# Conformer depthwise convolution on TensorE: all 31 taps as products over four taps of 32 channels, from copies of the input

**Profile.** The page is one execution under the profiler, slowest core; times in us unless marked ns, Lnnn a source line. Parts: engine busy times, 40 slices in busy tenths (PEclk is TensorE's granted clock), DMA queues, the critical chain, the costliest instruction groups (busy, mean ns, idle before and its releaser), DMA issues.

```text
span 2037.2 us, 35550 instructions
## 1 busy us (share of the span) xinstructions
PE 1990.5 (98%) x13898; PEld 1833.6 (90%) x13898; DVE 1614.4 (79%) x2918; ACT 959.7 (47%) x1642; POOL 794.6 (39%) x502
## 2 busy tenths in 40 slices
PE   8999999999999999999999999999999999999998
PEld 7899999999889988887898899999998899888886
DVE  7868998777666678878699879987876666678885
ACT  5654453444443444445655654444444434444443
POOL 1005018777740064642110050088778500447410
PEclk9999999999999999999999999999999999999999
DMA  6584557676664567996322344566677645578972
GB/s 226 207 313 158 169 162 160 151 166 165 178 186 164 176 201 274 324 342 226 135 93 70 119 145 158 171 153 150 167 160 174 186 164 181 196 263 308 315 257 97
DMA packets 165911, 387.55 MB, mean 190 GB/s; under 512 B 55921, under 2 KB 78705, under 8 KB 163441
## 3 DMA queue, kind: packets, MB, share of 16 engines
q1 hardware_dynamic: 113712, 332.58, 48.4%
q0 software_dynamic: 49152, 33.75, 10.6%
q10 hardware_dynamic: 2880, 18.96, 2.3%
HBM read 361.67 MB, written 23.54 MB: 189 GB/s over the span
## 4 chain that ended last, share of the span: by engine, by line
PE 81%; DVE 14%; issue 2%; ACT 2%; DMA 2%; DVEq 0%; ACTq 0%; SPq 0%
PE ps L956 15%; PE ps L957 15%; PE ps L958 15%; PE ps L987 11%; PE ps L988 11%; PE ps L989 11%; DVE w_lo L1566 2%; PE ps L1050 2%; DVE work L1452 2%; DMA land<-stream_dram 1%; PE ps L1033 1%; ACT w_hi L646 1%; DVE hidden L1452 1%; DVE hidden L1587 1%; DVE hidden L1578 1%
## 5 line engine op out<-in xcount | busy, mean ns | idle before, releaser
L1566 DVE TENSOR_TENSOR w_lo<-land,w_hi 128x1024 fp32r<-128x1024 f32 x562 | 686.9, 1223 | 281.2 <-ACT w_hi L646 280.0
L956 PE MATMUL ps<-act_hi,w_hi 128*128 128x288 f32 x2688 | 810.5, 302 | 16.4 <-DVE act_lo L1292 5.9
L646 ACT CAST w_hi<-land 128x1024 fp32r<-128x1024 f32 x592 | 621.6, 1050 | 420.6 <-PE ps L989 308.1
L957 PE MATMUL ps<-act_hi,w_lo 128*128 128x288 f32 x2688 | 797.2, 297 | 0.0
L958 PE MATMUL ps<-act_lo,w_hi 128*128 128x288 f32 x2688 | 794.5, 296 | 0.0
L562 POOL DMA_INDIRECT gates_d<-rstd x256 | 464.8, 1816 | 320.5 <-DVE rstd L1725 195.7
L956 PEld LDWEIGHTS ps<-act_hi,w_hi 128*128 128x128 f32 x2688 | 508.0, 189 | 21.8 <-issue 8.8
L958 PEld LDWEIGHTS ps<-act_lo,w_hi 128*128 128x128 f32 x2688 | 510.0, 190 | 0.0
L957 PEld LDWEIGHTS ps<-act_hi,w_lo 128*128 128x128 f32 x2688 | 508.9, 189 | 0.9
L987 PE MATMUL ps<-w_hi,g_hi 128*128 128x512 f32 x1024 | 403.1, 394 | 5.1 <-DVE g_lo L1877 5.1
L988 PE MATMUL ps<-w_lo,g_hi 128*128 128x512 f32 x1024 | 399.7, 390 | 0.0
(11 more groups left out here) (227 smaller groups left out, 1489.0 us busy)
## 6 DMA issues: line engine op xcount, KB each, us to landing
land<-stream_dram SPq DMA_DIRECT2D x592, 512.0 KB
gates_d<-hidden ACTq DMA_DIRECT2D x16, 1024.0 KB, 5.9
work<-gates_d SPq DMA_DIRECT2D x96, 128.0 KB, 4.2
act_d<-smp_stage SPq DMA_DIRECT2D x64, 64.0 KB, 3.3
gates_d<-rstd POOLq DMA_INDIRECT x256
hidden<-stream_dram,smp_idx POOLq DMA_INDIRECT x128, 5.8
x<-x_dram SPq DMA_DIRECT2D x4, 288.0 KB, 5.3
y_t_dram<-hidden SPq DMA_DIRECT2D x8, 144.0 KB, 1.9
```

The costliest lines, as they stand in the source:

```text
L646: nc.scalar.copy(w_hi[:, m, :], land[:, n % LANDS, :]).then_inc(w_hi_ready, 1)
L956: nc.tensor.matmul(out, w_hi[:, slot, wsl], hi, start=start, stop=False)
L957: nc.tensor.matmul(out, w_lo[:, slot, wsl], hi, start=False, stop=False)
L1566: V.tensor_tensor(w_lo[:, k, :], land[:, n % LANDS, :], w_hi[:, k, :].bitcast(F32), ALU.subtract).then_inc(lo_by_dve, 1)
```

**Starting point.**

- time, median of 3 runs: 2039.41 us (2038.99 to 2042.01)
- the profiled execution: its own time: 2039.13 us
- its span in the trace: 2037.2 us
- TensorE busy over the span: 1990.5 us (98%)
- VectorE busy: 1614.4 us (79%)
- ScalarE busy: 959.7 us (47%)
- GpSimd busy: 794.6 us (39%)
- mean DMA rate: 190 GB/s

**Reference program.**

```python
def causal_depthwise(x_ext, w, b):
    c = x_ext.shape[-1]
    y = lax.conv_general_dilated(
        x_ext, w[:, None, :].astype(x_ext.dtype), window_strides=(1,), padding='VALID',
        dimension_numbers=('NWC', 'WIO', 'NWC'), feature_group_count=c)
    return y + b.astype(x_ext.dtype)

def conformer_mixer(xn, conv_buf, w_pw1, b_pw1, dw_w, dw_b, ln_g, ln_b, w_pw2, b_pw2):
    p = xn @ w_pw1 + b_pw1
    z = p[..., :D_CONV] * jax.nn.sigmoid(p[..., D_CONV:])
    z_ext = jnp.concatenate([conv_buf.astype(z.dtype), z], axis=1)
    c = causal_depthwise(z_ext, dw_w, dw_b)          # 31 taps per channel
    c = jax.nn.silu(layernorm(c, ln_g, ln_b))
    y = c @ w_pw2 + b_pw2
    return y, z_ext[:, -(CONF_CONV_W - 1):]
```

**Patch.** No diagonal matrices and no taps on ScalarE or VectorE for the prompt. For each chunk, sixteen DMAs copy `z_ext` from SBUF to SBUF into `z_rep`: for each of four groups of 32 channels (side s), the four groups of 32 partitions hold those channels shifted by 0, 1, 2 and 3 tokens. A product then contracts over 128 partitions (four taps of 32 channels) and writes 32 partitions of PSUM; eight sets of four taps (31 and one of zeros) and four sides make 32 fp32 products of 256 columns a chunk. Their weights (128 x 32, a diagonal per tap) are made on VectorE for each chunk by one broadcast product of the selection matrix `smp_sel` and of `tap_rep`, which sixteen DMAs load once, near the end of layer 0. ScalarE adds the bias as it moves the sum from PSUM to `cv`. TensorE does a chunk's taps one slab later in its order than before; the last chunk's stand between the column sums of chunks 3 and 4. All copies and slabs are issued by SyncE.

```diff
-TAPS = (14, 14, 14, 14, 14, 14, 14, 22)
+SIDE = 32
+SIDES = P // SIDE
+TAP_SETS = -(-CF_W // SIDES)
+ZREP, ZROWS = TP + SIDES * (TAP_SETS - 1), TP + CF_W - 1
-CENTRE_AT = {5: (0, 1, 2), 6: (3, 4, 5, 6), 7: (7,)}
+CENTRE_AT = {5: (0, 1, 2), 6: (3,), 7: (4, 5, 6, 7)}
...
@@ SyncE, ahead of the slab's own DMA and behind it
+                for c in range(CH):
+                    if n == SLABS + IN0 + 2 * c + 7:
+                        sp.wait_ge(glu_ready, c + 1)
+                        if c >= 2:
+                            sp.wait_ge(taps_done, c - 1)
+                        for t in range(SIDES):
+                            wide = min(ZREP, ZROWS - t)
+                            for s in range(SIDES):
+                                sp.dma_start(z_rep[c % 2][SIDE * t:SIDE * t + SIDE, s, 0:wide],
+                                             z_ext[SIDE * s:SIDE * s + SIDE, c, t:t + wide]
+                                             ).then_inc(z_landed[c % 2], 16)
                 sp.dma_start(land[:, n % LANDS, :], stream[place]).then_inc(landed[n % LANDS], 16)
+                if n == BLOCK_START[2] + 8:
+                    sp.wait_ge(g_lo_ready, VISITS.index(BLOCK_START[2]) + 1)
+                    taps = cols_d[:, COLS["cf_dw_w"]:COLS["cf_dw_w"] + CF_W * CH].rearrange("p (k c) -> p k c", c=CH)
+                    for t in range(SIDES):
+                        for s in range(SIDES):
+                            sp.dma_start(tap_rep[SIDE * t:SIDE * t + SIDE, 0:len(range(t, CF_W, SIDES)), s, :],
+                                         taps[SIDE * s:SIDE * s + SIDE, t:CF_W:SIDES, :]).then_inc(taps_loaded, 16)
...
@@ ScalarE: tap_diagonals and side_taps are gone
+            def conv_out(c):
+                act.wait_ge(taps_done, c + 1)
+                nc.scalar.activation(cv[:, c, 0:TP], ps[:, NORM + c % 2, 0:TP], ACT.Identity,
+                                     bias=col("cf_dw_b", c)).then_inc(taps_read, 1)
...
@@ TensorE
             def conv_taps(c):
-                pe.wait_ge(glu_ready, c + 1)
+                pe.wait_ge(tap_w_ready, c + 1)
+                pe.wait_ge(z_landed[c % 2], 16 * SIDES * SIDES * (c // 2 + 1))
                 if c >= 2:
                     pe.wait_ge(taps_read, c - 1)
-                for k in range(TAPS[c]):
-                    pe.wait_ge(diag_ready, TAP0[c] + k + 1)
-                    nc.tensor.matmul(ps[:, NORM + c % 2, 0:TP], diag[:, k, :], z_ext[:, c, k:k + TP],
-                                     start=(k == 0), stop=(k == TAPS[c] - 1)).then_inc(tap_added, 1)
+                for m in range(TAP_SETS):
+                    for s in range(SIDES):
+                        mm = nc.tensor.matmul(ps[SIDE * s:SIDE * s + SIDE, NORM + c % 2, 0:TP],
+                                              tap_w[c % 2][:, SIDES * m + s, :],
+                                              z_rep[c % 2][:, s, SIDES * m:SIDES * m + TP],
+                                              start=(m == 0), stop=(m == TAP_SETS - 1))
+                mm.then_inc(taps_done, 1)
...
-                    if L == 1 and n % 2 and n > 1:
-                        conv_taps(n // 2 - 1)
+                    if L == 1 and n % 2 == 0 and n >= 4:
+                        conv_taps(n // 2 - 2)
...
                 if L == 1:
-                    conv_taps(CH - 1)
-                if L == 1:
+                    conv_taps(CH - 2)
                     for c in range(CH):
+                        if c == 4:
+                            conv_taps(CH - 1)
                         pe.wait_ge(centred, c + 1)
...
@@ VectorE: tap and conv are gone
+                def tap_weights(c):
+                    if c >= 2:
+                        dve.wait_ge(taps_done, c - 1)
+                    shape = [P, TAP_SETS * SIDES, SIDE]
+                    V.tensor_tensor(tap_w[c % 2], smp_sel[:, :].unsqueeze(1).to_broadcast(shape),
+                                    tap_rep[:, :, :, c].rearrange("p m s -> p (m s)").unsqueeze(2).to_broadcast(shape),
+                                    ALU.mult).then_inc(tap_w_ready, 1)
...
                 for c in range(CH):
+                    gate_in(c)
+                    tap_weights(c)
+                    split_lo(SLABS + IN0 + 2 * c + 1 + LEAD)
+                    glu(c)
                     if c < CH - 1:
                         split_lo(SLABS + IN0 + 2 * c + 2 + LEAD)
-                    if c < CH - 1:
-                        glu(c + 1)
-                    conv(c)
+                    sample_conv(c)
                     for k in CENTRE_AT.get(c, ()):
                         centre(k)
```

More of the change, by code:

```diff
@@ L21 @@
 RG_W, CF_W = 4, 31
-TAPS = (14, 14, 14, 14, 14, 14, 14, 22)
-TAP0 = [sum(TAPS[:c]) for c in range(CH + 1)]
+SIDE = 32
+SIDES = P // SIDE
+TAP_SETS = -(-CF_W // SIDES)
+ZREP, ZROWS = TP + SIDES * (TAP_SETS - 1), TP + CF_W - 1
 REST_FIRST, REST_LRU, REST_LN = 15, 15, 10
@@ L300, in build @@
         conv_prod = view(work_f, E, NSEQ, SL, ZROW)
-        diag = view(flat, CAND_SLOT * TP, max(TAPS), P)
-        cv_side = view(work_f, C, 2, 2, TP)
+        z_rep = [view(flat, 12640 + k * SIDES * ZREP, SIDES, ZREP) for k in range(2)]
+        tap_rep = view(flat, 16640, TAP_SETS, SIDES, CH)
+        tap_w = [view(work_f, C + k * TAP_SETS * P, TAP_SETS * SIDES, SIDE) for k in range(2)]
         cand = [view(flat, CAND_SLOT * TP, h, TOPK * TOPK) for h in (HEADS, HEADS, 2)]
@@ L429, in build @@
         gate_scaled = sem("gate_scaled")
-        diag_ready = sem("diag_ready")
-        tap_added = sem("tap_added")
+        taps_loaded = sem("taps_loaded")
+        tap_w_ready = sem("tap_w_ready")
+        z_landed = [sem("z_landed_0"), sem("z_landed_1")]
+        taps_done = sem("taps_done")
         taps_read = sem("taps_read")
-        side_ready = sem("side_ready")
         cv_ready = sem("cv_ready")
@@ L612, in _ @@
         def _(act):
-            def tap_diagonals(c):
-                for k in range(TAPS[c]):
[L616 to L635, removed]
+            def conv_out(c):
+                act.wait_ge(taps_done, c + 1)
+                nc.scalar.activation(cv[:, c, 0:TP], ps[:, NORM + c % 2, 0:TP], ACT.Identity,
+                                     bias=col("cf_dw_b", c)).then_inc(taps_read, 1)
             def split(n):
@@ L756, in layer @@
                         if n % 2:
-                            tap_diagonals(n // 2)
                             continue
+                        if n >= 6:
+                            conv_out(n // 2 - 3)
                         if n == 0:
@@ L764, in layer @@
                                              bias=col("cf_b_pw1", CH + c)).then_inc(evacuated[0], 1)
-                        if c == CH - 1:
+                        if c == PIVOT + 4:
                             act.wait_ge(summed, SUM_PIVOT + 1)
@@ L768, in layer @@
                                                  scale=1.0 / (PIVOT * P)).then_inc(std_ready, 1)
-                        if c:
-                            side_taps(c - 1)
-                    side_taps(CH - 1)
+                    conv_out(CH - 3)
                     for c in range(CH):
+                        if c == 4:
+                            conv_out(CH - 2)
+                            conv_out(CH - 1)
                         act.wait_ge(centred, c + 1)
@@ L1177, in layer @@
                         gate_blocks(n - 3)
-                    if L == 1 and n % 2 and n > 1:
-                        conv_taps(n // 2 - 1)
+                    if L == 1 and n % 2 == 0 and n >= 4:
+                        conv_taps(n // 2 - 2)
                     if L == 1 and n == 2 * PIVOT + 5:
+                        pe.wait_ge(taps_read, PIVOT)
                         column_sum(cv, cv_ready, 0, ACC, PIVOT)
                 if L == 1:
-                    conv_taps(CH - 1)
-                if L == 1:
+                    conv_taps(CH - 2)
                     for c in range(CH):
+                        if c == 4:
+                            conv_taps(CH - 1)
                         pe.wait_ge(centred, c + 1)
@@ L1449, in glu, with sample_conv @@
                         op0=ALU.add, op1=ALU.mult).then_inc(evacuated[1], 1)
[L1451 to L1456, removed]
+                def tap_weights(c):
[5 more added lines that the diff above has]
+                                    ALU.mult).then_inc(tap_w_ready, 1)
+                def sample_conv(c):
                     dve.wait_ge(glu_ready, c + 1)
@@ L1461, in conv @@
                                         wide_w[:, c, :, :].unsqueeze(1).to_broadcast(shape), ALU.mult))
[L1462 to L1471, removed]
+                    settle()
                     did(V.tensor_reduce(seqs(cv[:, c, TP:T]), conv_prod, AX_X, ALU.add))
-                    if c < CH - 1:
-                        split_lo(SLABS + IN0 + 2 * c + 3 + LEAD)
-                    dve.wait_ge(tap_added, TAP0[c + 1])
                     settle()
[L1478 to L1490, removed]
```

(20 more changed lines are left out.)

**Outcome.** Run time stayed within half a per cent, up by 0.24%.

The changed kernel takes 2044.31 us (median of 12 runs) against 2039.23 us for the kernel before (12 runs): a ratio of 1.0024, 95% interval 1.0017 to 1.0032. It is 5.1 us slower. The profiled executions have spans of 2040.1 us and, before, 2037.2 us. The profiled execution of the changed kernel took 2041.99 us, 2.3 us under its median, so what is read from it to single microseconds holds for that execution.

What follows compares the result with a forecast made beforehand. TensorE was to bound the input projection at 13.5 us a chunk (6.4 slabs, 7.1 taps). About 3 us lost there plus 0 to 8 us for loading taps stood behind the stated 2041 us, range 2014 to 2052.

Steps and rivals of the forecast that it cites:

- 3 us lost in the stage: Conformer input projection: last column sum ends at 1124 us against 1121.4 before, about 3 us lost.
- the load of the taps: Late in layer 0: loading replicated taps in thousands of 32-byte pieces may hold up a slab, 0 to 8 us.
- TensorE's taps: Each chunk: 32 products, 64 records, cost 33 x 0.216 = 7.1 us; with 6.4 us of slabs, 13.5 us.
- two at a time: Taps on TensorE: a quarter's second record waits for its first; only the next quarter's first runs beside it.
- The copies: Before the first taps: 16 issues of 0.33 us after the GLU, some 2 us landing; about 5 us show.
- no longer the limit: VectorE per chunk: loses 17 tap operations, gains a 1.2 us product, so 8 to 9 us, not limiting.
- The tail and the place where the last sum ends: After the last slab near 1102: taps 7 us, column sums 4, taps 7, last sums 4, ending at 1124.
- The strongest way to the other side: All four quarters run together: taps 3.4 to 4 us a chunk, last sum near 1098, time 2016 us.

**Why the prediction was right on the direction and the time, and where its steps failed.**

The forecast was 2041 us in a range of 2014 to 2052, with slower at 0.40 and faster at 0.38; measured were 2044.31 us, 5.1 us slower. The sum behind it had 3 us lost in the stage and 0 to 8 us for the load of the taps, so 2042 to 2050 us from the 2039.4 us before; the 2041 us stated lie below it. The number came out largely by luck: the forecast made TensorE the limit with taps that cost twice what they do, some 27 us too much over eight chunks ((7.1 - 3.7) x 8), and left out the limit that took their place, SyncE's issues.

**The main cause of the measured outcome: SyncE's queue.** The change frees both compute engines, and gives it back by issuing sixteen small DMAs a chunk from the engine that also issues the weight stream. Each issue takes SyncE 0.59 us with 0.04 us between, 10 to 11 us a chunk, and with the slabs and a store the period is 12.2 us in the mean, against 13.1 before. What the shorter period gains from the third to the eighth chunk, 5.4 us, is lost again on the way to the third: 3.6 us because VectorE now does the second chunk's GLU behind the first chunk's sample convolution (with half of the copies the two GLUs are as far apart, 8.3 us), and 2.0 us because the slabs wait behind the first sixteen copies. With half of the copies issued, the kernel took 2019.3 us, 25.0 us less. With all sixteen issued but only 4 of up to 284 columns in each, it stayed at 2045.4 us. With half of TensorE's tap products left out it stayed at 2043.8 us. So it is the number of issues, not their bytes and not the products. (In the run with half of the products the last two groups of taps ran at half the granted clock, 0.50, and took as long as whole groups, 3.64 us against 3.66; but in the middle of the stage TensorE was idle for 3 us of 12.5, and the chain of waits went through SyncE.)

**TensorE's taps: wrong by a factor of two.** The forecast held that in-order issue lets only two fp32 records run at a time, 7.1 us a chunk and 13.5 us with the slabs, and took that as the limit of the stage. The trace has 64 records in 3.66 us, 0.052 us each against 0.216 for a full-width record: the rate of four beside one another. The Trainium skill's page "TensorEngine Tiling (Array Packing)", section "Theoretical Speedup", gives a speedup of up to 4x for a dimension of at most 32, and the trace, with 0.216 / 0.052 = 4.2, agrees that all of it can be had. With half of the copies TensorE becomes the limit, at 10.2 us a chunk. Two groups of taps cost more than 3.66 us, the first and the seventh: behind 8.80 and 5.35 us of idle TensorE began them at a granted clock of 0.50, the lower of its two levels (1.2 GHz), and took 5.95 and 5.18 us. How the two records of one fp32 product get past each other inside a quarter, which was the argument for two at a time, no run here shows.

**The copies: in the sum once, and at half their price.** The forecast used the 0.33 us of a slab's issue for each copy, and let them show only at the start, some 5 us. They cost 0.59 us each and 0.04 us between, so sixteen take 10 us, and TensorE waited 8.8 us for the first ones. The greater miss is that they were treated as a latency with slack to the taps; they are occupancy of an in-order queue with the weight stream behind them. 16 x 0.33 us already filled 5.3 us of SyncE a chunk, and the sum for SyncE was not made. The Trainium skill's page "Perfetto Trace Analysis", section "What 'DMA-bound' means", has this case among the ways to be DMA-bound: the issuing engine's track is solid with DMA slices that are not data movement. The trace agrees, with SyncE issuing for 12.22 of 12.42 us at a DMA share of 0.46.

**VectorE: right that it is no longer the limit.** Said was 8 to 9 us a chunk; in two stretches of 12 and 12.5 us in the middle of the stage it is busy 7.4 and 7.8 us, a little less.

**The load of the taps: allowed 0 to 8 us, measured 4.1.** It was put down as small pieces that hold a slab up. Its sixteen issues held SyncE for 12.4 us in which no slab was asked for. Without it the kernel took 2040.2 us, 4.1 us less than the changed kernel, and that is most of the 5.1 us.

**The tail and the place where the last sum ends: right by chance.** 1124 us was forecast and 1125.3 measured, but as 4.3 us of later start and a stage as long as before, and not as a stage bound by TensorE. The strongest way to the other side, four quarters together and the last sum near 1098 us for 2016 us, is nearly what half of the copies gave: taps of 3.7 us and 2019.3 us. It had the right TensorE, and lacked SyncE.

**What to carry to other kernels.**

Add up a period for every engine that the work passes, those that only issue DMAs too: number of issues times what one takes, and look at the timeline of the issuing engine, since the busy table does not count it. A shorter period in the middle of a stage is not yet a shorter stage: add up its start and its end as well. Where a change replaces compute by many small DMAs, count them before their bytes, and ask what stands behind them in the same queue. Moving issues to another engine moves their time into that engine's order: look first at what waits for its next instruction. When an experiment takes work from TensorE, read the granted clock with it: idle time before a group can cost what the lighter group saves.

**What the runs showed of the hardware that was not expected.**

- Four fp32 products with 32-column weights, each on its own quarter of the array's columns, come at four times the rate: 0.052 us a record against 0.216.
- After 6.38 and 5.05 us without a product, 32 such records took 3.64 us at a granted clock of 0.50 (1.2 GHz), as long as 64 at the full clock (3.66 us).
- Issuing a DMA of 32 rows from SBUF to SBUF takes 0.59 us on SyncE and 0.61 us on ScalarE, and the same on SyncE for 0.5 KB as for 35.5 KB, while a 512 KB slab's takes 0.33 us (the median over the kernel before). The Trainium skill's page "DMA: Bandwidth & Descriptors", section "Issuing engines are not separate DMA queues", calls the time to start a DMA "usually small relative to the DMA itself"; here it is 0.59 us against 1.9 us to landing, a third, and back to back it was the limit. What makes a copy's issue dearer than a slab's is open; between the batches of copies the slabs' own issues took 0.43 to 0.58 us.
